# Another order of VectorE's and ScalarE's work inside the differential, stick-breaking and sliding attention layers

### What is the reference?

```python
def diff_attention(...):          # 8 heads of 2 x 64
    s = einsum(q, k) * scale + bias;  s = where(dist >= 0, s, NEG)
    p = softmax(s)
    a = p[:, :, 0] - lam_full * p[:, :, 1]
    o = einsum(a, v)
    return rmsnorm(o, subln) * (1.0 - lambda_init)

def stick_breaking_attention(...):  # 16 heads of 64
    z = einsum(q, k) * scale
    log_1m_beta = where(strict, log_sigmoid(-z), 0.0)
    between = cumsum(log_1m_beta, reverse=True) - log_1m_beta
    a = where(strict, exp(log_sigmoid(z) + between), 0.0)
    return einsum(a, v)

def sliding_window_attention(...):  # 16 query heads, 4 key heads, window 128
    s = einsum(q, kb) * 64 ** -0.5 + bias;  s = where(valid, s, NEG)
    p = softmax(concatenate([s, sink]))[..., :-1]
    return einsum(p, vb)

# every layer: x = x + m @ w_o[layer]
```

### Which lines change?

Four calls move inside their loops. On ScalarE, in the differential layers, the high part of a turned-back group (`out_hi`) goes ahead of the copy of another group's turned probabilities and of the scaling of a third group's values. On VectorE, in the sliding layer, the low part of the values (`values_lo`) goes ahead of the maxima. On VectorE, in the stick-breaking layer, four of the splits of weight blocks, those at h = 7, 11, 19 and 23, move to the end of the next half block. No instruction is added or taken away.

```diff
--- before.py
+++ after.py
@@ -809,12 +809,12 @@
                 if form == "stick" and h in at["parts"]:
                     t_hi(at["parts"].index(h))
                 if form == "diff":
+                    if h in at["back"]:
+                        out_hi(at["back"].index(h))
                     if h in at["turn"]:
                         copy_turned(at["turn"].index(h))
                     if h in at["values"]:
                         scale_values(at["values"].index(h))
-                    if h in at["back"]:
-                        out_hi(at["back"].index(h))
                 elif form == "stick":
                     if h in at["values"]:
                         stick_hi(at["values"].index(h))
@@ -1872,6 +1872,10 @@
                         take(0)
                     if h % 2 and 1 <= i < N:
                         take(i)
+                    if form == "slide":
+                        for g in range(ph["groups"]):
+                            if at["values"][g] == h:
+                                values_lo(g)
                     if h in at["scores"]:
                         (copy_scores if form == "stick" else maxima)(at["scores"].index(h))
                     if form == "diff":
@@ -1894,7 +1898,7 @@
                         if h in at.get("pool", ()):
                             pool_lo(at["pool"].index(h))
                         for g in range(ph["groups"]):
-                            if at["values"][g] == h:
+                            if at["values"][g] == h and form != "slide":
                                 values_lo(g)
                         if h - 1 in at["scores"]:
                             sums(at["scores"].index(h - 1))
@@ -1904,8 +1908,11 @@
                         split(b + 2)
                     if h == 3 and ph["n"] == 0:
                         setup_rest()
-                    if h % 2 and i < N + (2 if a == 1 else 3):
+                    late = at["parts"][::2] if form == "stick" else ()
+                    if h % 2 and i < N + (2 if a == 1 else 3) and h not in late:
                         split(b + 3)
+                    if h - 1 in late:
+                        split(b + 2)
                     if h == 4 and ph["n"] == 0:
                         lambdas()
 
```

### Where does the old version spend its time?

How to read it: one execution, slowest core, us unless ns; L and a number is a source line. 1 busy time by engine, 2 the same in 40 slices (tenths; PEclk the granted TensorE clock), 3 DMA queues, 4 the chain that set the end, 5 groups by cost and what they waited for, 6 DMA issues and landing times.

```text
span 1779.8 us, 35522 instructions
## 1 busy us (share of the span) xinstructions
PE 1755.8 (99%) x14256; PEld 1710.6 (96%) x14256; DVE 1256.6 (71%) x1827; ACT 1007.0 (57%) x1504; POOL 87.4 (5%) x138
## 2 busy tenths in 40 slices
PE   8999999999999999999999999999999999989998
PEld 7999999989999998999999999999999999989997
DVE  7668868877787886787876677788555776565555
ACT  5676555656655566655566755566443655364343
POOL 2000000022000013000000000003000020000000
PEclk9999999999999999999999999999999999999999
DMA  9444655534565545565554456555555554536552
GB/s 288 153 148 153 208 183 159 190 129 132 166 213 177 175 162 161 166 212 178 170 186 143 143 181 199 187 176 193 190 183 175 168 164 139 167 123 196 180 179 92
DMA packets 238423, 306.34 MB, mean 172 GB/s; under 512 B 13698, under 2 KB 212916, under 8 KB 238268
## 3 DMA queue, kind: packets, MB, share of 16 engines
q1 hardware_dynamic: 236692, 300.27, 52.2%
q0 software_dynamic: 1504, 4.28, 0.7%
q10 hardware_dynamic: 104, 0.07, 0.0%
HBM read 303.53 MB, written 1.07 MB: 171 GB/s over the span
## 4 chain that ended last, share of the span: by engine, by line
PE 90%; DVE 4%; ACT 3%; DMA 1%; issue 1%; POOL 0%; DVEq 0%; ACTq 0%; POOLq 0%
PE ps L1029 28%; PE ps L1030 28%; PE ps L1031 28%; PE ps L1194 1%; ACT sb_w_hi L858 1%; DVE sb_w_lo L1574 1%; DMA sb_bias<-bias_dram 1%; PE ps L1214 1%; DMA sb_raw<-in_da_w_qkv 0%; PE ps L1244 0%; PE ps L1231 0%; PE ps L1186 0%; DVE sb_a_hl L1588 0%; PE ps L1311 0%; PE ps L1042 0%
## 5 line engine op out<-in xcount | busy, mean ns | idle before, releaser
L1029 PE MATMUL ps<-sb_a_hl,sb_w_hi 128*128 128x256 f32 x3120 | 892.4, 286 | 8.0 <-ACT sb_a_hl L905 3.1
L1030 PE MATMUL ps<-sb_a_hl,sb_w_hi 128*128 128x256 f32 x3120 | 883.3, 283 | 0.0
L1031 PE MATMUL ps<-sb_a_hl,sb_w_lo 128*128 128x256 f32 x3120 | 883.2, 283 | 0.0
L1574 DVE TENSOR_TENSOR sb_w_lo<-sb_raw,sb_w_hi 128x2048 fp32r<-128x2048 f32 x283 | 646.7, 2291 | 327.4 <-ACT sb_w_hi L858 327.0
L858 ACT ACTIVATE sb_w_hi<-sb_raw 128x2048 fp32r<-128x2048 f32 x283 | 538.3, 1906 | 239.7 <-PE ps L1031 230.2
L1029 PEld LDWEIGHTS ps<-sb_a_hl,sb_w_hi 128*128 128x128 f32 x3120 | 598.5, 192 | 18.4 <-issue 10.0
L1030 PEld LDWEIGHTS ps<-sb_a_hl,sb_w_hi 128*128 128x128 f32 x3120 | 598.6, 192 | 0.8
L1031 PEld LDWEIGHTS ps<-sb_a_hl,sb_w_lo 128*128 128x128 f32 x3120 | 598.7, 192 | 0.0
L1029 PE MATMUL ps<-sb_hh,sb_w_hi 128*128 128x256 f32 x912 | 257.1, 282 | 0.0
L1030 PE MATMUL ps<-sb_hl,sb_w_hi 128*128 128x256 f32 x912 | 256.8, 282 | 0.0
L1031 PE MATMUL ps<-sb_hh,sb_w_lo 128*128 128x256 f32 x912 | 256.6, 281 | 0.0
(11 more groups left out here) (251 smaller groups left out, 1443.0 us busy)
## 6 DMA issues: line engine op xcount, KB each, us to landing
sb_raw<-in_ffn_w_up SPq DMA_DIRECT2D x102, 1024.0 KB, 5.4
sb_raw<-in_ffn_w_down SPq DMA_DIRECT2D x66, 1024.0 KB, 4.9
sb_raw<-in_da_w_qkv SPq DMA_DIRECT2D x24, 1024.0 KB, 6.0
sb_raw<-in_ffn_w_gate SPq DMA_DIRECT2D x22, 1024.0 KB, 5.3
sb_raw<-in_w_o SPq DMA_DIRECT2D x16, 1024.0 KB, 5.0
sb_raw<-in_sb_w_qkv SPq DMA_DIRECT2D x12, 1024.0 KB, 5.2
sb_raw<-in_xa_wkv SPq DMA_DIRECT2D x8, 1024.0 KB, 5.4
sb_raw<-in_w_in SPq DMA_DIRECT2D x8, 1024.0 KB, 5.6
```

What stands on the lines that cost most here:

```text
L1029: pe.matmul(o, hi1, hi2, start=start, stop=False, skip_group_check=True)
L1030: pe.matmul(o, hi1, lo2, start=False, stop=False, skip_group_check=True)
L1031: return pe.matmul(o, lo1, hi2, start=False, stop=stop, skip_group_check=True)
L1574: dve.tensor_tensor(w_lo[:, a % RING, :], raw[:, a % RING, :], w_hi[:, a % RING, :].bitcast(F32), ALU.subtract).then_inc(lo_ready, 1)
```

### How long did it take before?

| | |
|---|---|
| profiled execution | 1781.53 us, its span 1779.8 us |
| TensorE matmul busy | 1755.8 us (99%) |
| VectorE busy | 1256.6 us (71%) |
| ScalarE busy | 1007.0 us (57%) |
| GpSimd busy | 87.4 us (5%) |
| chain that ended last | TensorE 90%, VectorE 4%, ScalarE 3% |
| split on VectorE (L1574) | 283 of 2291 ns |
| split on ScalarE (L858) | 283 of 1906 ns |
| granted TensorE clock | 0.999 of full speed |

### What was predicted before the run?

The prediction took TensorE to bound the kernel; 2.4 + 1.7 + 0.5 = 4.6 us of its waits, about 3.8 us net, gave 1777.2 us, range 1774.0 to 1780.6 us.

### Faster or slower?

About level: a run takes 0.27% less time than it did.

The changed kernel takes 1776.51 us (median of 10 runs, 1775.62 to 1777.20) against 1780.81 us before (median of 10 runs beside it, 1780.50 to 1782.04). The medians differ by 4.3 us, 0.24%. The ratio is 0.9973, 95% interval 0.9965 to 0.9981, which is 4.8 us or 0.27% of the time before; the interval, 3.4 to 6.2 us, holds both. The profiled execution's span is 1775.4 us, 4.4 us shorter.

A forecast was written before the change was run, and what follows sets the result against it.

The forecast's parts named there:

- Bound by TensorE, so only its waits can be won: Whole kernel: TensorE busy 1755.8 of 1779.8 us; reordering VectorE and ScalarE only gives back its waits in three layers.
- The stick-breaking term: Stick-breaking layer: with the split behind them, low part and subtraction start some 1.2 us earlier, saving three waits, 2.4 us.
- No new wait of TensorE behind a postponed split: Stick-breaking layer: the split ends about 3 us later, but its block is used four half blocks on.
- The differential term: Differential layers: ScalarE's high part goes ahead of the copy and small operations, saving most of 1.7 us in four waits.
- The sliding term: Sliding layer: the low part passes ahead of the maxima, saving up to 0.5 us.
- The maxima's 0.9 us: Differential layers: VectorE, freed earlier, may also give back part of TensorE's 0.9 us wait for the maxima.
- The 0.8 us taken off: From 4.6 us to 3.8 us net: TensorE meets next waits earlier; sliding maxima and differential copies start later.
- The sum: Three layers' terms: 2.4 + 1.7 + 0.5 = 4.6 us, or 5.5 us with the maxima's wait; about 3.8 us net.
- The way to a slower kernel: Differential layers: ScalarE's chain, 0.5 us later per group, delays the values' product, and splits hold back a load; 1783 us.

### Why was the prediction right, and where its terms were off?

**The main cause.** In the stick-breaking layer TensorE waited three times, 2.4 us in all, for a VectorE subtraction that a 2.29 us split of a weight block held up. At two of the three places the subtraction and the low part before it stood straight behind the split. At the middle one the split worked through two other engines: GpSimd's masks, which ran into it, took 3.48 instead of 1.43 us, ScalarE's high part waited for them, and the low part for that. With four such splits moved behind the subtraction the waits vanish and the layer takes 101.2 instead of 104.3 us; with these four moves alone the kernel took 1778.85 us against 1781.54, ratio 0.9984. With the splits left ahead of the subtraction but behind the low part, it took 1784.07 us, and the waits grew to 4.3 us. The moves in the differential and sliding layers alone gave 1779.29 us, ratio 0.9989.

**Bound by TensorE, so only its waits can be won: held.** The busy time of TensorE hardly moved (1755.8 and 1756.6 us). Of the 4.8 us that the four attention layers gave by the traces, 3.6 us are idle time of TensorE that the profile showed. The other 1.2 us stand beside the six waits that went, as the next paragraph tells.

**The stick-breaking term, 2.4 us: right in cause, too small.** The low part and the subtraction were forecast to start some 1.2 us earlier; at the first place the subtraction starts 1.28 us earlier (348.67 against 349.95 us). The forecast read this one place for all three; that the middle wait, the longest, came by way of the masks it did not see, and that moving the split would end it all the same was luck. The worth is 3.1 us. The idle time shown is not the whole cost of a wait: three waits of 2.4 us cost 104.3 - 101.2 = 3.1 us, and the three of 4.3 us in the kernel with the split in between cost 106.2 - 101.2 = 5.0 us, both times 0.7 us more than shown, 0.23 us a wait. The matmuls around the first wait show where it lies, in the kernel before

```profile
350.11 0.28 PE L1031 MATMUL ps<-sb_w_hi,sb_a_hl 128*128 128x256 f32 x1
351.10 0.47 PE L1283 MATMUL ps<-sb_a_hl,sb_upper_r 128*128 128x512 f32 x1 [0.72 <-DVE sb_work L1835]
351.41 0.28 PE L1284 MATMUL ps<-sb_a_hl,sb_ones_r 128*128 128x256 f32 x1
```

and in the changed one:

```profile
350.13 0.28 PE L1031 MATMUL ps<-sb_w_hi,sb_a_hl 128*128 128x256 f32 x1
350.24 0.39 PE L1283 MATMUL ps<-sb_a_hl,sb_upper_r 128*128 128x512 f32 x1
350.48 0.28 PE L1284 MATMUL ps<-sb_a_hl,sb_ones_r 128*128 128x256 f32 x1
```

The idle time is counted from the end of the matmul before, but without a wait the next one starts 0.11 us behind the start of that matmul, 0.17 us ahead of its end. And behind the wait the following matmul comes 0.31 us after the suffix matmul instead of 0.24. Together that is the 0.23 us.

**No new wait of TensorE behind a postponed split: held.** At the first place the split's start moved from 346.87 to 349.60 us and the next load's issue from 349.19 to 351.92 us. Neither TensorE nor the layer's length shows anything of it.

**The differential term, most of 1.7 us: too large.** The idle time fell from 1.7 to 0.9 us, two waits of four, worth 0.5 us in the first layer and 0.6 in the last. The waits come in pairs, one pair a layer. In the first layer of the kernel before:

```profile
70.74 0.41 PE L1332 MATMUL ps<-sb_ident,sb_work 128*128 128x128 f32 x2 [0.60 <-DVE sb_a_hl L1864]
...
74.92 0.41 PE L1332 MATMUL ps<-sb_ident,sb_work 128*128 128x128 f32 x2 [0.23 <-DVE sb_a_hl L1864]
```

The first wait of the pair goes because the high part now runs at 66.84 us, ahead of the copy and the scaling, where it ran at 69.60. The second stays and grows from 0.23 to 0.47 us, and the changed kernel's timeline shows why:

```profile
71.94 0.47 ACT L801 ACTIVATE sb_a_hl<-ps,sb_gains 128x256 fp32r<-128x256 f32 x1
72.08 2.29 DVE L1574 TENSOR_TENSOR sb_w_lo<-sb_raw,sb_w_hi 128x2048 fp32r<-128x2048 f32 x1 [4.25 <-ACT sb_w_hi L858]
...
74.29 0.48 DVE L1864 SCALAR_TENSOR_TENSOR sb_a_hl<-ps,sb_gains,sb_a_hl 128x256 fp32r<-128x256 f32 x1
...
74.92 0.41 PE L1332 MATMUL ps<-sb_ident,sb_work 128*128 128x128 f32 x2 [0.47 <-DVE sb_a_hl L1864]
```

The high part is done at 72.41 us, but VectorE has entered a split and comes to the low part only at 74.29. TensorE, with the first wait gone, is there some 0.7 us earlier in the layer and the low part only 0.5 us earlier, so a part of the gain goes into this wait. It is the pattern of the stick-breaking layer again, and the prediction looked at ScalarE's order alone. That moving this split too would end the wait is argued from the trace; it was not run.

**The sliding term, up to 0.5 us: held.** The wait is gone and the layer 0.6 us shorter.

**The maxima's 0.9 us, of which VectorE's freed time might give a part: nothing came.** The wait is 0.9 us in both kernels. VectorE itself waits there 3.2 us for GpSimd's masked bias table, in both kernels, so that an earlier free VectorE has nothing to start on:

```profile
DVE sb_work L1773 <- POOL sb_bias L599: 3.2, 1, 3.2
```

**The 0.8 us taken off because other waits would come: about half came.** In both differential layers the second wait of the pair grew from 0.23 to 0.47 us, 0.5 us in all, since TensorE met it earlier, as forecast. Of the other two sources named, the later maxima of the sliding layer and the later copies of the differential layers, no wait came.

**The sum: right partly by luck.** The three terms were put at 4.6 us and gave 3.1 + 1.1 + 0.6 = 4.8 us: the differential term was 0.6 us too large, the other two 0.8 us too small, and the errors nearly cancel. Taking off 0.8 us, of which 0.5 is already inside the 1.1, left 3.8 us against the 4.3 us of the medians, or 1777.2 us against 1776.51 measured.

**The way to a slower kernel: did not happen.** ScalarE's copy and scaling were to start 0.5 us later. At the first such place the high part ran from 66.84 to 67.31 us, before TensorE was done turning the group that the copy waits for, and ScalarE was idle a further 0.52 us before the copy. No new wait for the copy or for a weight load came into the list of TensorE's waits.

### What carries over to other kernels?

On an engine that works in program order, read each wait of the bounding engine back one instruction further than its releaser: what stood ahead of it? A long operation whose result is needed much later (here a 2.29 us split, used four half blocks on) belongs behind the short one that is needed next. It is enough to move it past the last instruction of the short chain; half of the way, past the low part only, cost 2.5 us instead of saving 2.7. Look also for waits that run through further engines, as the longest of the three did here: the split slowed GpSimd's masks, for which ScalarE and then VectorE waited. When the worth is summed up, count each removed wait with 0.23 us beside the idle time shown, as measured here, and take off what the next wait of the same kind grows by.

### What did the runs show of the hardware?

A wait of TensorE costs more than the idle time shown before the waiting matmul. At the three places of the stick-breaking layer the suffix matmul takes 0.47 to 0.48 us behind a wait and 0.39 us where the wait is gone; over the layer three waits cost 0.7 us beyond their idle time, in two kernels with different waits.

GpSimd's mask and VectorE's split get in each other's way. One mask operation takes 401 to 409 ns at its fastest and at its median, and 2452 ns at its longest, the one that met the split; in turn that split took 2.49 instead of 2.29 us. The line of the mask in the kernel before (durations ns min/median/max):

```profile
L584 POOL TENSOR_SCALAR_AFFINE_SELECT sb_work<-sb_work x32: 401/409/2452, 342.6 to 422.1; 128x256 f32<-128x256 f32 x32
```

The Trainium skill, page SBUF — State Buffer, section Terms, describes a pair of memory ports for which VectorE and GpSimd arbitrate, held for a whole instruction while "the loser **fully blocks**"; by that rule a mask that begins just after a split waits for its end. The trace agrees: the two mask operations end at 363.33 + 3.48 = 366.81 us, just behind the split's end at 366.54, and the long one of 2.45 us so began at 364.36, just behind the split's start at 364.05. After the change the slow masks are others (a pair at 350.63 us takes 1.88 instead of 0.77 us), and TensorE waits for none of them.
